# Recurrence scan: both directions side by side, turned by transposes in place of products

## The edit

The decayed inputs of both directions are written side by side into a tile of their own, `BF` (two, in turn), and no longer over `bT`. GpSimd copies the values of both directions side by side into `VF`, one chunk ahead. Both are then turned by four transposes of 128x128, as the keys were. The two tiles for right sides become one (`RS`), and one semaphore (`x_ready`) now stands for both the first update and the couplings. `BF[1]` and `VF` lie in columns of `GT` that are no longer needed.

```diff
-    RS1 = scan_a.take(512).rearrange("p (d j v) -> p d j v", d=2, j=4)
-    RS2 = scan_a.take(512).rearrange("p (h j v) -> p h j v", h=2, j=4)
+    RS = scan_a.take(512).rearrange("p (a j v) -> p a j v", a=2, j=4)
...
-    VT = [room.take(512).rearrange("p (j h v) -> p j h v", j=4, h=2) for room in (scan_a, scan_b)]
+    VT = [scan_a.take(512).rearrange("p (j h v) -> p j h v", j=4, h=2) for _ in range(2)]
+    by_direction = lambda t: t.rearrange("p j (d t) -> p j d t", d=2)
+    BF = [scan_b.take(512).rearrange("p (j d t) -> p j d t", j=4, d=2), by_direction(GT[0][:, :, 0:P])]
+    VF = by_direction(GT[1][:, :, P:2 * P])
...
-            b = lambda j, d, h: bT[d][HALF[h], j, chunk_at(d, i)]
+            b = lambda j, d, h: BF[i % 2][HALF[h], j, d, :]
...
-        def turn_keys(i):
+        def turn(source, place):
             for j in ALL:
-                ins = M.transpose(VALUE_BANK[:, P * j:P * j + P], KFT[i % 2][:, j].rearrange("p d t -> p (d t)"), ident)
+                ins = M.transpose(place(j), source[:, j].rearrange("p d t -> p (d t)"), ident)
             ins.then_inc(tok_done.sem, 1)
 
-        def turn_by_product(i, bank, source):
-            for j in ALL:
-                for d in range(2):
-                    ins = M.matmul(bank[HALF[d], P * j:P * j + P], source(d)[:, j, chunk_at(d, i)], ident,
-                                   start=True, stop=True)
-            ins.then_inc(tok_done.sem, 1)
+        def turn_values():
+            pe.wait_ge(values_set)
+            turn(VF, of_pair(KEY_BANK))
 
         def forward(s, i, lv):
             pe.wait_ge(x_ready)
-            if lv == 1:
-                pe.wait_ge(nt_ready)
...
-            turn_by_product(i, VALUE_BANK, lambda d: vT)
+            turn_values()
...
-                turn_keys(i)
-                turn_by_product(i, INPUT_BANK, lambda d: bT[d])
+                turn(KFT[i % 2], of_pair(KEY_BANK))
+                turn(BF[i % 2], of_pair(INPUT_BANK))
...
-            V.tensor_tensor(bT[d][:, :, at], bT[d][:, :, at], PM[:, d], ALU.mult)
+            V.tensor_tensor(BF[i % 2][:, :, d, :], bT[d][:, :, at], PM[:, d], ALU.mult)
...
     def rwkv_pool(pool):
+
+        def set_values(i):
+            for d in range(2):
+                ins = G.tensor_copy(VF[:, :, d, :], vT[:, :, chunk_at(d, i)])
+            ins.then_inc(values_set.sem, 1)
+
         for i in range(NCH):
             for s in range(2):
                 if i:
                     pool.wait_ge(p_done, 1 if s else 9)
                 G.tensor_copy(X[:, 2 * s:2 * s + 2].rearrange("p j h t -> p (j h) t"),
                               ident64.unsqueeze(1).to_broadcast([P, 4, RC])).then_inc(x_filled.sem, 1)
+            if i == 0:
+                pool.wait_ge(exps_ready, 4)
+                set_values(0)
+            if i + 1 < NCH:
+                pool.wait_ge(tok_done, 3 if i else 1)
+                set_values(i + 1)
```

More of the change, by code:

```diff
@@ L1243, in build @@
     grams_ready, x_filled = signal("grams_ready"), signal("inverse_filled")
-    x_ready, nt_ready, xt_last = signal("inverse_ready"), signal("couplings_ready"), signal("turned_inverse_last")
+    x_ready, xt_last = signal("inverse_ready"), signal("turned_inverse_last")
     p_done, p_ready, dx_done = signal("half_product_done"), signal("half_product_ready"), signal("step_done")
@@ L1249, in build @@
     out_done, state_ready = signal("outputs_done"), signal("state_ready")
+    values_set = signal("values_set")
     def chunk_of(d, i):
@@ L1260, in pair @@
         return banks[:, 1024 * s:1024 * s + 1024].rearrange("p (b c) -> p b c", b=2)[:, :, at:at + n]
-    VALUE_BANK, INPUT_BANK = psum[6], psum[7]
+    KEY_BANK, INPUT_BANK = psum[6], psum[7]
+    of_pair = lambda bank: lambda j: bank[:, P * j:P * j + P]
     def quads(out, lhs, rhs, js, start=lambda j: True, stop=lambda j: True):
@@ L1344, in solve @@
                   lambda j, d, h: XP[i % 2][j // 2][HALF[h], j % 2, 1, 64 * d:64 * d + 64],
-                  lambda j, d, h: RS1[HALF[h], d, j, :], ALL).then_inc(sa_done.sem, 1)
+                  lambda j, d, h: RS[HALF[h], d, j, :], ALL).then_inc(sa_done.sem, 1)
         y = lambda j, d, h: psum[6 + d][HALF[h], 64 * j:64 * j + 64]
         new = lambda j, d, h: psum[6 + d][HALF[h], 256 + 64 * j:320 + 64 * j]
-        solved = lambda j, d, h: RS2[HALF[d], h, j, :]
+        solved = lambda j, d, h: RS[HALF[d], h, j, :]
         def outputs_old(i):
@@ L1462, in rwkv_act @@
                     if lv == 1 and s == 0:
-                        keep_tokens(VT[i % 2], VALUE_BANK)
+                        keep_tokens(VT[i % 2], KEY_BANK)
                 if i and lv == 1:
-                    keep_five(sa_done, sa_ready, RS2, 256)
+                    keep_five(sa_done, sa_ready, RS, 256)
                 if lv == 5 and i + 2 < NCH:
@@ L1469, in rwkv_act @@
             if more:
-                keep_tokens(KTOK, VALUE_BANK)
+                keep_tokens(KTOK, KEY_BANK)
                 keep_tokens(BTOK, INPUT_BANK)
-            keep_five(rhs_done, rhs_ready, RS1, 0)
-        keep_five(sa_done, sa_ready, RS2, 256)
+            keep_five(rhs_done, rhs_ready, RS, 0)
+        keep_five(sa_done, sa_ready, RS, 256)
     def rwkv_dve(dve):
@@ L1493, in update @@
         def update(s, at, lv):
-            V.copy_predicated(X[:, 2 * s:2 * s + 2].rearrange("p j h t -> p h j t"),
-                              level_mask[lv].unsqueeze(1).unsqueeze(1).to_broadcast([P, 2, 2, RC]),
-                              pair(s, at, P).rearrange("p h (j t) -> p h j t", j=2)).then_inc(x_ready.sem, 1)
+            return V.copy_predicated(X[:, 2 * s:2 * s + 2].rearrange("p j h t -> p h j t"),
+                                     level_mask[lv].unsqueeze(1).unsqueeze(1).to_broadcast([P, 2, 2, RC]),
+                                     pair(s, at, P).rearrange("p h (j t) -> p h j t", j=2))
         def couplings(i, s):
@@ L1500, in couplings @@
                             pair(s, 0, 256).rearrange("p h (j c) -> p h j c", j=2),
-                            order_mask.unsqueeze(1).unsqueeze(1).to_broadcast([P, 2, 2, P]), ALU.mult).then_inc(nt_ready.sem, 1)
+                            order_mask.unsqueeze(1).unsqueeze(1).to_broadcast([P, 2, 2, P]), ALU.mult).then_inc(x_ready.sem, 1)
         def keep_scores_k(h):
@@ L1539, in next_update @@
             dve.wait_ge(dx_done)
-            update(s, P, lv)
+            update(s, P, lv).then_inc(x_ready.sem, 1)
         for d in range(2):
```

## What the kernel has to compute

```python
def rwkv7_scan(r, w, k, v, kk, b, s0):
    def step(s, inp):
        r_t, w_t, k_t, v_t, kk_t, b_t = inp
        sa = jnp.einsum('bhvk,bhk->bhv', s, kk_t)
        s = s * w_t[:, :, None, :] - sa[..., None] * b_t[:, :, None, :] + v_t[..., None] * k_t[:, :, None, :]
        return s, jnp.einsum('bhvk,bhk->bhv', s, r_t)
...
    for d in range(2):
        s0 = jnp.zeros((bn, B_HEADS, B_HEAD, B_HEAD), jnp.float32)
        y_c, s_c = rwkv7_scan(*rwkv_dir_inputs(prep_c, d), s0)
        y_l, _ = rwkv7_scan(*rwkv_dir_inputs(prep_l, d), s_c)
```

## The kernel as it stood

| | before |
|---|---|
| median of three runs | 3159.08 us |
| profiled execution | 3165.54 us |
| its span | 3163.8 us |
| TensorE matmuls busy | 2936.0 us (93%) |
| TensorE weight loads busy | 2405.8 us (76%) |
| VectorE busy | 1892.8 us (60%) |
| ScalarE busy | 1143.9 us (36%) |
| GpSimd busy | 390.9 us (12%) |

### Its profile

The page is one execution under the profiler, slowest core; times in us unless marked ns, Lnnn a source line. Parts: engine busy times, 40 slices in busy tenths (PEclk is TensorE's granted clock), DMA queues, the critical chain, the costliest instruction groups (busy, mean ns, idle before and its releaser), DMA issues. The chain is left out here.

```text
span 3163.8 us, 64297 instructions
## 1 busy us (share of the span) xinstructions
PE 2936.0 (93%) x27902; PEld 2405.8 (76%) x27902; DVE 1892.8 (60%) x3068; ACT 1143.9 (36%) x2054; POOL 390.9 (12%) x276
## 2 busy tenths in 40 slices
PE   6999799979999999999979999989988999988998
PEld 4777577768788877787767887877777787877787
DVE  3134655576555552473678986357768655776854
ACT  4111444444111121243554443245353425445242
POOL 1332000224334300342001000010000000000000
PEclk9999899989999999999999999989988999997999
DMA  8652000021121211121002222322101222210222
GB/s 315 258 213 81 2 4 5 5 99 54 53 66 60 66 60 60 58 67 47 1 21 74 93 93 87 106 74 80 48 4 48 88 93 69 74 36 3 74 87 80
DMA packets 62741, 229.88 MB, mean 73 GB/s; under 512 B 7457, under 2 KB 7969, under 8 KB 62241
## 3 DMA queue, kind: packets, MB, share of 16 engines
q1 hardware_dynamic: 62496, 226.26, 21.1%
HBM read 224.14 MB, written 2.10 MB: 72 GB/s over the span
## 5 line engine op out<-in xcount | busy, mean ns | idle before, releaser
L2720 DVE SCALAR_TENSOR_TENSOR x_all<-arena,vec,x_all 128x512 f32<-128x512 f32 x240 | 180.0, 750 | 10.4 <-ACT arena L2842 3.2
L371 PE MATMUL bank<-h_high_ffn,w_high_ffn 128*128 128x256 f32 (+1 forms) x656 | 169.2, 340 | 7.0 <-ACT arena L1940 7.0
L371 PE MATMUL bank<-h_low,w_high_ffn 128*128 128x256 f32 (+1 forms) x656 | 168.7, 338 | 0.0
L371 PE MATMUL bank<-h_high_ffn,ring_low 128*128 128x256 f32 (+1 forms) x656 | 167.2, 335 | 0.0
L1990 DVE SCALAR_TENSOR_TENSOR bank<-arena,vec,bank 128x512 f32<-128x512 f32 (+1 forms) x220 | 150.2, 701 | 25.5 <-DVE bank L1988 0.2
L2107 DVE SCALAR_TENSOR_TENSOR arena<-arena,vec 128x512 f32<-128x512 f32 x176 | 132.3, 752 | 21.9 <-ACT arena L2067 16.4
L371 PE MATMUL bank<-h_high_b,w_high_b 128*128 128x512 f32 x320 | 131.2, 410 | 13.8 <-DVE ring_low L2054 7.9
L371 PE MATMUL bank<-h_high_d,w_high_d 128*128 128x512 f32 x336 | 136.1, 405 | 4.3 <-ACT arena L2847 4.3
L371 PEld LDWEIGHTS bank<-h_high_ffn,w_high_ffn 128*128 128x128 f32 x656 | 123.3, 188 | 20.5 <-issue 7.3
L371 PEld LDWEIGHTS bank<-h_low,w_high_ffn 128*128 128x128 f32 x656 | 125.2, 191 | 13.7
L371 PEld LDWEIGHTS bank<-h_high_ffn,ring_low 128*128 128x128 f32 x656 | 123.7, 189 | 14.2
(11 more groups left out here) (615 smaller groups left out, 7630.4 us busy)
## 6 DMA issues: line engine op xcount, KB each, us to landing
arena<-in_ada_w_dram SPq DMA_DIRECT2D x96, 512.0 KB, 6.1
ring<-in_ffn_up_dram SPq DMA_DIRECT2D x88, 512.0 KB, 3.3
ring<-in_d_branch_dram SPq DMA_DIRECT2D x56, 512.0 KB, 3.3
ring<-in_ffn_down_dram SPq DMA_DIRECT2D x48, 512.0 KB, 3.3
ring<-in_d_in_dram SPq DMA_DIRECT2D x32, 512.0 KB, 3.4
ring<-in_ab_in_dram SPq DMA_DIRECT2D x19, 512.0 KB, 7.3
ring<-in_c_in_dram SPq DMA_DIRECT2D x17, 512.0 KB, 3.4
ring<-in_d_join_dram SPq DMA_DIRECT2D x16, 512.0 KB, 3.3
```

The lines of the kernel that those rows point to most:

```text
L371: ins = M.matmul(bank_of(tile % 2 if pair is None else pair, seg), w[:, at], x(k, seg), start=first, stop=last)
L2720: ins = V.scalar_tensor_tensor(y, halves2(cpad[i][:, tap:tap + LAT]), w, y, ALU.mult, ALU.add)
```

## Forecast, written ahead of the run

The prediction took TensorE to bound the kernel where the change acts. It summed 11 x 0.55 + 12 x 0.40 to a gain of about 10.9 us and predicted 3148.5 us, from 3144 to 3154.5.

## On the chip

Change in run time: -0.58%.

The kernel after takes 3140.81 us (median of four runs, 3139.49 to 3147.51), the kernel before 3161.19 us in the same comparison (four runs, 3157.64 to 3164.61). The ratio is 0.9942, with a 95% interval of 0.9926 to 0.9958: 18.3 us less, between 13.3 and 23.4.

A forecast was written before the change was run, and what follows sets the result against it.

The forecast's parts named there:

- The direction and the cause: TensorE's scan: faster, chance 0.83, because turns by eight float32 products (1.03 us) become four transposes (0.59 us).
- inputs' turn: TensorE, all but the last chunk (11): turning decayed inputs by transposes saves 0.55 us each, passing through whole.
- values' turn: TensorE, all twelve chunks: turning the values by transposes saves about 0.40 us each, limited by ScalarE's copy.
- The two terms: Savings on TensorE from the inputs' turn, 11 x 0.55 us, and the values' turn, 12 x 0.40 us.
- The copies on GpSimd: GpSimd, each chunk: two copies of about 0.51 us, a chunk ahead and from almost idle, should be hidden.
- The slower outcome: Values' copies not hidden, or slowing VectorE as much: costs 12 x 1.02 us, about 3161 us; chance of slower 0.04.
- The step that failed: Whole kernel: the gain is 11 x 0.55 + 12 x 0.40, about 10.9 us.

## Looking back

### Why the prediction was right in its mechanism and too small in its sum

**The direction and the cause were right.** The forecast was that TensorE bounds the scan and that each turn by products (eight float32 products, 1.03 us) is replaced by four transposes at about half the time. That is the main cause of the measured gain: with both turns put back to products and everything else of the change kept, the kernel took 3158.02 us against 3160.13 us before, a ratio of 0.9992 (0.998 to 1.0004). With the inputs' turn alone by transposes it was 6.6 us faster than before, with the values' turn alone 5.7 us.

**The two terms were nearly right.** The inputs' turn was put at 0.55 us a chunk, 0.44 us from the keys' transposes and up to 0.15 us from a gap that two equal turns in a row would share. It measured 0.58 us: of the ten steps of a chunk, each from one of ScalarE's copies of half products to the next, the one that holds this turn went from 6.65 to 6.07 us at its shortest. The values' turn was put at 0.40 us, cut by ScalarE, which has to copy the turned values before the old outputs may start. It measured 0.58 us less in its own step and 0.14 us more in the next, so 0.44 us; in the trace after, ScalarE's copy ends at 423.99 and the old outputs start at 424.05 us.

**The copies on GpSimd are hidden**, as forecast: they end 20 us before the turn that reads them. The slower outcome, about 3161 us if the turn waited for them, did not come.

**The step that failed is the sum.** It put 11 x 0.55 + 12 x 0.40 = 10.9 us as the whole gain and took the rest of each chunk as fixed, which puts the time that TensorE loses in pauses at no change; the prediction was 3148.5 us, in a range of 3144 to 3154.5, and the measured time 3140.81 us, 18.3 us (13.3 to 23.4) below the kernel before. Between the two profiled executions the span fell by 18.1 us, and these come apart as follows. In the scan, from the first to the last of ScalarE's copies of half products, 259.59 us became 242.64 us, 17.0 us less. The shortest steps of ten chunks account for 10.4 us of it, and the turns in the first and last chunk for about 1.6: 12 us by the turns. About 0.45 us is the clock: before, TensorE, which had been busy for 0.8 us of the 8 us from 352 to 360, still ran at a granted 0.50 (1.2 GHz) for the first 0.9 us of the scan, up to 364.34 us; after, the clock rose at 362.01 us, just ahead of the scan. The other 4.5 us are time above the shortest steps, 1.30 us in the mean chunk before and 0.91 us after, and most of it is pauses of TensorE: it comes to every 256th of its matmuls and weight loads, wherever that falls, and at about half of these places it stops for 0.1 to about 1 us. At these places alone the mean chunk lost 1.16 us before and 0.88 us after, so some 3 of the 4.5 us are found there; the rest is not assigned. A last 1.2 us of the 18.1 lies ahead of the scan, where the change does next to nothing; in a second trace of the kernel after it was 0.3 us, so it is chance.

**The pauses move with the count of instructions**, and so a change of the count moves their cost. With 16 small products (64 records) put ahead of the scan of the kernel after, the two pauses that were followed came 31 matmuls earlier, the mean chunk rose from 20.95 to 21.30 us and the scan from 242.64 to 246.94 us. With 64 products (256 records) the pauses fell back to their places and the mean chunk to 20.86 us. So in the traces part of the surplus is not a merit of transposes; it is where the pauses happen to fall in this kernel.

**What stays open.** How much of the miss in the measured times is pauses, and how much is chance, is not settled. The kernel after, run again on another chip, was 11.7 us faster than before (ratio 0.9963, 0.9949 to 0.9978), which the turns alone would explain and which is a saving that the forecast range allowed (4.6 to 15.1 us below the 3159.08 us that it started from), although the scan of its trace was as short as that of the first (242.85 us, with 0.86 us a chunk above the shortest steps). Outside the scan these two traces of one kernel differ by 5.0 us, so a difference of that size between comparisons needs no cause in the change. The two intervals overlap from 0.9949 to 0.9958, 13 to 16 us. The kernel shifted by 64 records has 4.3 us more in the scan of its trace, yet its ratio of 0.9967 (0.9955 to 0.9979) cannot be told from 0.9963. And with both turns by products, nearly the same count of records as before, the time above the shortest steps was 1.1 us a chunk against 1.30 in the one trace of before, so 0.2 us of the fall to 0.91 can be chance.

### What to carry to other kernels

Several float32 operands that are to be turned are best laid side by side to a full 128x128 and turned by transposes: here four transposes took 0.49 to 0.59 us against 1.03 us for eight products with the identity, and a second such turn right behind the first cost 0.43 us where the first alone cost 0.59. What a shorter group gives is read from the next wait behind it; here 0.14 of 0.58 us went back to ScalarE. In an unrolled stretch where TensorE is always busy, an estimate from durations should leave some microseconds to each side for pauses that move with the count of instructions, and a trace of the same kernel with a few instructions added ahead shows how far they shift; in the medians here that did not stand out from chance.

### What the runs showed of the hardware that was not expected

At every 256th record of TensorE, matmuls and weight loads counted together, the engine may pause. In the eight traces the time above the shortest steps, most of it such pauses, was 0.82 to 1.30 us of a chunk of 21 to 22 us.

Four transposes of 128x128 before products of 128x64 took 0.59 us to the next group, and eight before products of 64x64 took 1.02 us: four more cost 0.43 us, and so about 0.16 us comes once. Four transposes before other 128x128 transposes took 0.49 us, so about 0.10 us of it belongs to the change to another shape. The change from 64x64 to 128x128 costs as much: 16 products took 0.39 us to a 128x128 transpose behind them (450.79 to 451.18 us in the trace after) and 0.28 us to another group of 64x64 tiles (451.55 to 451.83). The Trainium skill states in "TensorEngine Tiling (Array Packing)", section "Key Properties", that a change of tiling mode drains the engine. The trace agrees, for both directions, at about 0.1 us a change.

Sixty-four small products in a gap where TensorE had stood idle for 7.3 us took over 13 us, at a granted clock of 0.50, which is the level of 1.2 GHz. That is 0.11 us for each matmul, against 0.03 us at the same clock for the scan's first products, which use the four quarters of the array in turn where the added ones all use one quarter and one place. So work put into a gap is not free there, and the low clock is only a part of its price.
